# Keeping all normalised tokens on chip and issuing projection, Fourier and output-projection matmuls inside the attention loop

**Profile.** How to read it: one execution, slowest core, us unless ns; L and a number is a source line. 1 busy time by engine, 2 the same in 40 slices (tenths; PEclk the granted TensorE clock), 3 DMA queues, 4 the chain that set the end, 5 groups by cost and what they waited for, 6 DMA issues and landing times.

```text
span 2210.0 us, 36013 instructions; the slowest of 8 cores (2188.3 to 2210.0 us)
## 1 busy us (share of the span) xinstructions
PE 1972.8 (89%) x12489; PEld 1022.0 (46%) x12623; DVE 812.5 (37%) x1903; ACT 917.6 (42%) x1232; POOL 142.1 (6%) x164
## 2 busy tenths in 40 slices
PE   2698879888887888879899999998999999999998
PEld 1454443555454545454444444444444444444443
DVE  3444531353535354554422222222274522222246
ACT  2232313888898988851311011120665411001121
POOL 0000000000000000000221001100022222001100
PEclk9877789999999999989999999999999999999999
DMA  8212015100001000104788116561001488306622
GB/s 186 77 39 77 20 43 165 48 2 1 2 1 20 2 21 21 33 8 153 110 114 116 24 20 77 77 95 49 1 1 30 68 115 114 39 9 77 77 68 105
DMA packets 129790, 127.11 MB, mean 58 GB/s; under 512 B 5073, under 2 KB 110801, under 8 KB 129618
## 3 DMA queue, kind: packets, MB, share of 16 engines
q0 software_dynamic: 107232, 69.22, 23.0%
q1 hardware_dynamic: 22386, 55.59, 8.0%
HBM read 185.61 MB, written 8.39 MB: 88 GB/s over the span
## 4 chain that ended last, share of the span: by engine, by line
PE 80%; DVE 8%; issue 6%; ACT 4%; DMA 2%; DVEq 0%; SPq 0%; ACTq 0%
PE psum L864 14%; PE psum L866 14%; PE psum L884 14%; PE psum L676 11%; PE psum L632 7%; PE psum L488 3%; ACT arena L664 3%; PE psum L463 3%; PE psum L787 2%; PE psum L1023 2%; PE psum L1015 2%; DVE arena L662 2%; DVE arena L695 1%; PE psum L966 1%; DVE arena L419 1%
## 5 line engine op out<-in xcount | busy, mean ns | idle before, releaser
L656 ACT ACTIVATE arena<-psum,arena 128x1024 bf16<-128x1024 f32 x412 | 421.9, 1149 | 31.8 <-PE psum L633 31.2
L676 PE MATMUL psum<-arena 128*128 128x129 bf16 x4096 | 336.8, 227 | 66.7 <-ACT arena L664 50.2
L676 PEld LDWEIGHTS psum<-arena 128*128 128x128 bf16 x4096 | 245.8, 100 | 196.4 <-issue 196.4
L864 PE MATMUL psum<-arena 128*128 128x512 bf16 x1378 | 329.9, 379 | 3.4 <-DVE arena L203 1.8
L866 PE MATMUL psum<-arena 128*128 128x512 bf16 x1380 | 329.8, 379 | 1.5
L870 ACT ACTIVATE arena<-psum 128x512 f32<-128x512 f32 x176 | 104.9, 597 | 495.9 <-PE psum L864 490.2
L884 PE MATMUL psum<-arena 128*128 128x512 bf16 x1379 | 304.2, 379 | 1.5
L871 DVE TENSOR_TENSOR arena<-psum,arena 128x512 bf16<-128x512 f32 x176 | 121.4, 691 | 460.9 <-PE psum L866 455.0
L632 PE MATMUL psum<-arena 64*128 64x512 bf16 x512 | 200.0, 391 | 29.8 <-ACT arena L656 10.1
L662 DVE TENSOR_TENSOR arena<-psum,arena 128x512 f32<-128x512 f32 x200 | 125.7, 685 | 259.4 <-PE psum L633 245.5
L864 PEld LDWEIGHTS psum<-arena 128*128 128x128 bf16 x1408 | 137.6, 98 | 167.2 <-issue 2.0
(11 more groups left out here) (112 smaller groups left out, 1591.8 us busy)
## 6 DMA issues: line engine op xcount, KB each, us to landing
arena<-w POOLq DMA_DIRECT2D x88, 512.0 KB, 7.0
arena<-x SPq DMA_DIRECT2D x14, 1024.0 KB, 6.3
arena<-w POOLq DMA_DIRECT2D x44, 256.0 KB, 8.7
arena<-x SPq DMA_DIRECT2D x20, 512.0 KB, 4.2
arena<-dft SPq DMA_DIRECT2D x8, 1024.0 KB, 10.4
out<-arena SPq DMA_DIRECT2D x16, 512.0 KB, 2.7
arena<-wfo SPq DMA_DIRECT2D x8, 512.0 KB, 4.3
arena<-w_uv POOLq DMA_DIRECT2D x4, 1024.0 KB, 20.2
```

The costliest lines, as they stand in the source:

```text
L656: k.op("act", lambda: nc.scalar.activation(out=Pb[pb], in_=Lq[i], func=AF.Exp, bias=arg, scale=1.0), reads=[LB[i], bconstB], writes=[PB[pb]])
L676: fns.append(lambda m=m, qt=qt, bnk=bnk, j=j: nc.tensor.matmul(Obank[:, bnk, j * 129:(j + 1) * 129], lhsT=Pb[pb][:, m * 512 + qt * 128:m * ...
L864: k.group("pe", [(lambda kk=kk: nc.tensor.matmul(bank(b1), lhsT=w13[sl][:, 0, kk, jj * 128:(jj + 1) * 128], rhs=hnT_[:, kk, ts], start=(kk ...
```

**Starting point.**

| what | value |
|---|---|
| time, median of 3 (lowest to highest) | 2198.88 us (2197.75 to 2200.32) |
| profiled execution: its own time, span of its slowest core | 2211.51 us, 2210.0 us |
| spans of the eight cores | 2188.3 to 2210.0 us |
| mean granted TensorE clock of the cores | 0.956 to 0.969 |
| PE (TensorE matmuls) busy | 1972.8 us, 89% |
| PEld (TensorE weight loads) busy | 1022.0 us, 46% |
| DVE (VectorE) busy | 812.5 us, 37% |
| ACT (ScalarE) busy | 917.6 us, 42% |
| POOL (GpSimd) busy | 142.1 us, 6% |
| DMA traffic | 127.11 MB, mean 58 GB/s |

**Task.**

```python
def even_mixer(h, w_in, w_out, rel_table, lambdas, subln_g, lam_init):
    z = h @ w_in                       # h is normalised; (B, S, 2048)
    zf, zq, zk, zv = split(z, 512)
    f = fourier_mix(zf)                # real part of a 2-D DFT over positions and group channels
    lam = exp(sum(lf[0] * lf[1])) - exp(sum(lf[2] * lf[3])) + lam_init
    a = diff_attention(q, k, v, rel_table, lam, lam_init, subln_g)
    return concatenate([f, a]) @ w_out

def one_block(args):                   # in diff_attention: 4 heads, two maps of 64 channels each
    bias = rel_table[t5_bucket(kpos[None, :] - qpos[:, None])]
    logits = einsum('bqhjd,bkhjd->bhjqk', qi, k)
    p = softmax(logits + bias, axis=-1)
    a = p[:, :, 0] - lam * p[:, :, 1]
    return einsum('bhqk,bkhe->bqhe', a, v)   # then rms_norm over the head's 128 channels
```

**Modification.**

- The normalised, transposed tokens get one 64 KiB buffer per partition for all 4096 tokens. The stage ahead of the loop projects keys, queries and values of heads 0 and 1 only, beside the whole folded Fourier input; transposes of the next group are interleaved with the projections of this one. The barriers up to the end of the output projection go, except the last; buffers that share addresses are tracked one by one.
- The Fourier part over positions, the projections for heads 2 and 3, and the output projection become items of a queue. After each tile of the attention loop `pump` issues some of their matmuls by a credit of 1.72, 0.9 or 2.0 per tile. All items write PSUM bank 7 in the loop, and VectorE empties it. What is left when the loop ends is issued behind it with all banks.
- In the 100 tiles with a varying bias, ScalarE takes the exponential of the logits straight from PSUM, and VectorE multiplies it by the exponential of the bias (taken once per table). The order of the key tiles spreads these tiles over an iteration. A tile's multiplication with the values is issued one tile later than before, and the exponentials have four buffers in place of three.
- The eight accumulators use three PSUM banks in place of four, and the epilogue of an iteration is handed out in small pieces, two per tile. The output projection adds to a residual loaded into place by DMA.

```diff
+        hnT = view(0, [128, 8, S], BF16)
+        KTh = {0: view(64, [128, S], BF16), 1: view(72, [128, S], BF16), 2: view(104.5, [128, S], BF16), 3: view(64, [128, S], BF16)}
...
+        QT01 = view(80, [128, 2, 2048], BF16)
+        Vp = [view(88, [128, 32, 2, 130], BF16), view(116.5, [128, 32, 2, 130], BF16)]
...
+        def do_tr(n):
+            if n >= 32:
+                return
+            tl = tile_of(n)
+            bi = next_bank()
+            bb = bank_bf(bi)
+            k.group("pe", [(lambda kk=kk: nc.tensor.transpose(out=bb[:, kk * 128:(kk + 1) * 128], in_=hn[n % 3][:, kk * 128:(kk + 1) * 128], identity=ident))
+                           for kk in range(8)], reads=[hnB[n % 3], identB], writes=[bankB[bi]])
+            evac(hnT[:, :, tl * 128:(tl + 1) * 128], bb.rearrange("p (a b) -> p a b", a=8), [bankB[bi]], [hnTB[tl]], eng=("act" if n % 2 else "dve"))
+            if n + 2 < 32:
+                if (n + 2) % 4 == 0:
+                    rstd((n + 2) // 4)
+                apply(n + 2)
+                if (n + 2) % 4 == 3 and n // 4 + 2 < 8:
+                    load_x(n // 4 + 2)
...
+            proj_k(0)
+            do_tr(n0)
+            proj_k(1)
+            if g + 2 < 8:
+                squares(g + 2)
+            do_tr(n0 + 1)
+            proj_v(0)
+            do_tr(n0 + 2)
+            proj_v(1)
+            do_tr(n0 + 3)
+            proj_q()
+            if g == 0:
+                fold_wz()
+            proj_z(0)
+            proj_z(1)
+            for a in pairs[g]:
+                if a < 8:
+                    fold2(a)
...
+        def pump(rate, flush=False):
+            fstate["credit"] = min(fstate["credit"] + rate, 4.0)
...
+                    it_["b"] = next_bank() if flush else 7
+                    fstate["cur"], fstate["i"] = it_, 0
+                    k.acquire("pe", reads=it_["rd"], writes=[bankB[it_["b"]]])
+                it_ = fstate["cur"]
+                i, n_ = fstate["i"], len(it_["fns"])
+                m_ = n_ - i if flush else min(n_ - i, max(1, int(fstate["credit"] / it_.get("unit", 1.0))))
+                fns = [(lambda f=f: f(it_["b"])) for f in it_["fns"][i:i + m_]]
+                if not flush:
+                    fstate["credit"] -= m_ * it_.get("unit", 1.0)
+                fstate["i"] = i + m_
+                if fstate["i"] == n_:
+                    k.group("pe", fns, reads=it_["rd"], writes=[bankB[it_["b"]]], acquire=False)
+                    fstate["cur"] = None
+                    it_["fin"](it_["b"])
...
+        def dft_item(c, fi):
+            l0 = (0, 128, 260, 388)[fi]
+            base = 0 if c < 2 else 8
+            ct, st_ = tabs
+            T_ = ct if fi < 2 else st_
+            fns = [(lambda b, a=a: nc.tensor.matmul(bank(b), lhsT=Zf[:, base + a, l0:l0 + 128], rhs=T_[:, a, :], start=(a == 0), stop=False, skip_group_check=True)) for a in range(8)]
...
+        def load_half_b():
...
+        def kq_item(w_, wn, h, dst, dstB, j, scale):
+            fns = [(lambda b, kk=kk: nc.tensor.matmul(bank(b), lhsT=w_[:, kk, :], rhs=hnT[:, kk, j * 512:(j + 1) * 512], start=(kk == 0), stop=(kk == 7))) for kk in range(8)]
+            it_ = mm_item(fns, hnTB[4 * j:4 * j + 4], None)
...
+            it_["fin"] = lambda b: evac(dst[:, j * 512:(j + 1) * 512], bank(b), [bankB[b]], [dstB()[j]], scale=scale, eng="dve")
+            return it_
...
+        fq.append(load_item(load_half_b))
+        fq.append(wait_item(10))
+        for j in range(4):
+            fq.append(kq_item(wq2, "q2", 2, QTh[2], lambda: QTB[2], j, 0.125))
+        for j in range(8):
+            fq.append(kq_item(wk2, "k2", 2, KTh[2], lambda: KTB[2], j, None))
+            fq.append(v_item(2 * j))
+            fq.append(v_item(2 * j + 1))
...
+        def op_item(t, half):
+            hs_ = slice(half * 512, (half + 1) * 512)
+            fns = [(lambda b, kk=kk: nc.tensor.matmul(bank(b), lhsT=(fT[:, kk, t * 128:(t + 1) * 128] if kk < 4 else aT[:, kk - 4, t * 128:(t + 1) * 128]),
...
+            it_["load"] = load
+            it_["fin"] = lambda b: k.op("dve", lambda: nc.vector.tensor_tensor(out=hres[:, t, hs_], in0=bank(b), in1=hres[:, t, hs_], op=ALU.add),
+                                        reads=[bankB[b]], writes=[hB[t][half]])
...
+            if ebB is None:
+                k.op("act", lambda: nc.scalar.activation(out=Pb[pb], in_=Lq[i], func=AF.Exp, bias=bconst[:, col:col + 1], scale=1.0),
+                     reads=LBs + [bconstB], writes=[PB[pb]])
-                    k.op("dve", lambda: nc.vector.tensor_tensor(out=Tb[tb][:, m, :], in0=Lq[i][:, ms], in1=arg, op=ALU.add),
-                         reads=[LB[i], argB], writes=[TB[tb][m]])
-                k.op("act", lambda: nc.scalar.activation(out=Pb[pb], in_=Tb[tb].rearrange("p m q -> p (m q)"), func=AF.Exp),
-                     reads=TB[tb], writes=[PB[pb]])
+                k.op("act", lambda: nc.scalar.activation(out=Tn.rearrange("p m q -> p (m q)"), in_=Lq[i], func=AF.Exp), reads=LBs, writes=[TnB])
+                k.op("dve", lambda: nc.vector.tensor_tensor(out=Pb[pb].rearrange("p (m q) -> p m q", m=2), in0=Tn, in1=eb.unsqueeze(1).to_broadcast([128, 2, 512]), op=ALU.mult),
+                     reads=[TnB, ebB], writes=[PB[pb]])
...
+            def queue_tr():
+                fns = [(lambda b, q_=q_: nc.tensor.transpose(out=bank_bf(b)[:, q_ * 128:(q_ + 1) * 128], in_=a_t[:, q_ * 128:(q_ + 1) * 128], identity=ident)) for q_ in range(4)]
...
+                fq.insert(0, it_)
+                if h == 3:
+                    fq.extend([op_item(t, half) for t in range(4 * qc, 4 * qc + 4) for half in range(2)])
...
+        def rate_of(G):
+            if G < 250:
+                return 1.72
+            if G < 384:
+                return 0.9
+            return 2.0
...
+        for G in range(NG + 1):
+            if G < NG:
...
+                softmax_tile(G)
+                if G + 2 < NG:
...
+                    qk(G + 2)
+            if G >= 1:
+                av(G - 1)
...
+            if G < NG:
+                pump(rate_of(G))
...
+        warm_pe(12)
+        pump(0, flush=True)
+        stY_box = {"ffn0": nt_stats(list(range(0, 8)))}
```

More of the change, by code:

```diff
@@ L24 @@
 class Buf:
[L25 removed]
+    __slots__ = ("name", "w", "r", "sem", "cnt", "key", "over", "lo", "hi")
     def __init__(self, name):
@@ L33, in __init__, with events @@
         self.key = None
+        self.over = ()
+        self.lo = self.hi = 0.0
+    def events(self):
+        evs = [self.w] if self.w is not None else []
+        evs.extend(self.r.values())
+        for o in self.over:
+            evs.extend(o.events())
+        return evs
 class KB:
@@ L44, in __init__, with tile, place, retire @@
         self.load = dict(act=0.0, dve=0.0)
+        self.regions = []
+    def tile(self, name, lo, size):
+        b = Buf(name)
+        b.lo, b.hi = lo, lo + size
+        b.over = [o for o in self.regions if o.lo < b.hi and b.lo < o.hi]
+        self.regions.append(b)
+        return b
+    def place(self, lo, size, bufs):
+        for b in bufs:
+            b.lo, b.hi = lo, lo + size
+        over = [o for o in self.regions if o.lo < lo + size and lo < o.hi]
+        for b in bufs:
+            b.over = over
+        self.regions.extend(bufs)
+        return bufs
+    def retire(self, lo, size):
+        self.regions = [o for o in self.regions if not (lo <= o.lo and o.hi <= lo + size)]
     def _wait(self, e, evs):
@@ L130, in pick, with build @@
         return e
-def build(stage=99, debug=False):
+def build():
     nc = bass.Bass("TRN2", target_bir_lowering=False)
@@ new lines, in build @@
+        QTB = {}
+        QTB[0] = QTB[1] = k.place(80, 8, [Buf("QT") for _ in range(8)])
+        VB = {0: k.place(88, 16.25, [Buf("V") for _ in range(16)])}
+        onesB = [k.tile("ones0", 88, 16.25)]
+        wzTB = k.tile("wzT", 104.5, 8)
+        ZfB = k.place(104.5, 16.125, [Buf("Zf%d" % i) for i in range(16)])
+        rowB = k.tile("rowb", 120.75, 2.5)
+        eoB = [[k.tile("eo", 125 + 4 * i, 4) for _ in range(2)] for i in range(2)]
+        xtB = [[k.tile("xt%d" % i, 133 + 16 * i + 4 * t, 4) for t in range(4)] for i in range(2)]
@@ L389, in build @@
+        wB = dict(k=k.tile("wk", 165, 4), q=k.tile("wq", 169, 4), v=k.tile("wv", 173, 4))
+        WzpB = k.tile("Wzp", 177, 8)
+        gvecB = k.tile("gvec", 185, 4)
+        hnB = [k.tile("hn%d" % i, 189 + 2 * i, 2) for i in range(3)]
+        rawB = [k.tile("raw%d" % i, 195 + i, 1) for i in range(4)]
+        constB = k.tile("fconst", 199, 0.5)
         pairs = [(8, 9)] + [(8 - g, 9 + g) for g in range(1, 7)] + [(0, 1)]
@@ L413, in normA, with rstd @@
+        def rstd(g):
+            st = normY[g]
             normY[g] = (st, newton(st, 4, 1.0 / D))
[L415 to L425, removed]
@@ L437, in fold_wz @@
+        squares(0)
+        rstd(0)
+        apply(0)
+        apply(1)
+        warm_pe(24)
+        do_tr(0)
+        do_tr(1)
+        squares(1)
+        do_tr(2)
```

(167 more changed lines are left out.)

638 lines of the change are left out of this document (272 added, 366 removed).

**Estimate beforehand.** With inserted work, TensorE was taken to bound the attention loop. The terms -105 (projections) - 57 (Fourier) + 46 (loop) - 44 (behind it) = -160 us took 2199 us to 2039 us; predicted 2040 us, range 1985 to 2105 us.

**Effect.** The kernel now needs 4.3% less time.

The kernel takes 2105.53 us (median; 2103.81 to 2106.31), a ratio of 0.9574 with a 95% interval of 0.9555 to 0.9593: 93 us faster. In some executions, whatever the kernel, the cores of a die run at a lower granted clock and the time is longer; every time here is the median of the executions without this. The profiled execution has a span of 2104.1 us on core 7. The profiled execution of before had 2210.0 us, 11 us above its median, so between the two traces the difference is 106 us and not 93.

A forecast was written before the change was run, and what follows sets the result against it.

The forecast's parts named there:

- the terms for what leaves its place: Time removed around the attention loop: projection stage -105 us, Fourier stage -57 us, stretch behind the loop -44 us.
- the waits of TensorE in the attention loop: Attention loop: waits for the single shared bank, for tables and at iteration ends add about 45 us.
- The projection stage: Ahead of the loop: 291 us falls to an estimated 185 us, TensorE's share to about 140 us; -105 us.
- pays for part: Attention loop: bias multiplication takes VectorE out of the logits' path, paying for part of the added time; no separate size.
- The Fourier stage: Between projections and loop, from 315 us to 371.9 us: it moves into the loop, -57 us.
- The loop: Attention loop, 604 us before: 456 us plus 149 us inserted TensorE work, plus about 45 us waits: 650 us, +46 us.
- The case that the prediction made against itself: In-order TensorE queue hides nothing: loop +194 us, projection stage held at 240 us (-51 us), 2241 us; slower 0.03.
- Behind the loop: After the loop: 79 us to 1055 us shrink to epilogue, a quarter of output projection and statistics, about 35 us; -44 us.
- The base: Whole kernel: the forecast's deltas, sum -160 us, were taken off 2199 us, giving 2039 us.
- Hiding: Attention loop: TensorE has little slack, starting the next logits after 0.89 us against ScalarE's 1.02 us per tile.

**Why the prediction missed.**

It said 2040 us, 1985 to 2105, and faster; the time is 2105.5 us, half a microsecond above the range. The direction was right, and so were the terms for what leaves its place, to within 28 us. One term of the sum was mis-sized: the waits of TensorE in the attention loop, put at 45 us, measured 88 us, and TensorE's busy time there was 27 us over as well. The projection stage gained 28 us more than forecast, which by luck hid part of this.

**The main cause of the measured gain** is that the work costs less in the loop than where it stood: the stretch ahead of the attention loop lost 190 us, the loop gained 115 us, and 33 us went behind it. Ahead of the loop TensorE is busy for 148 us less and idle for 42 us less, and it had a granted clock of 0.83 there. In the loop, at 0.97, it is busy for 123.5 us more, and idle for 88 us where it was idle for 96 us before. How much of this the clock makes was not taken apart.

One condition of it was shown: the tiles with a varying bias must not hold up the logits. With the bias added again ahead of the exponential, and everything else kept, the kernel took 2273.0 us: 167 us more than the change and 72 us more than the kernel before. TensorE then stood idle for 167.8 us ahead of the logits matmuls, 16.2 us with the multiplication. The prediction said only that the multiplication takes VectorE out of the path of the logits and "pays for part" of the inserted work. In the kernel before, TensorE waited 50 us for these exponentials; the prediction did not work out what the same addition costs in a loop where VectorE also empties the inserted items and these tiles are spread. Which of these two makes it so much dearer is open, since the old order of the tiles was not tried in the new loop.

**The projection stage** was put at -105 us, from TensorE's share and an estimate for the waits. It lost 133 us (291 to 158). TensorE's idle time ahead of the transposes fell from 75.7 to 18.2 us. With the four transposes of a group in a row again the kernel took 2122.0 us, so the interleaving is worth 17 us; the rest of that fall was not taken apart.

**The Fourier stage** leaving its place was put at -57 us, and is just that: the first logits come about 1 us behind the last matmuls of the projection stage.

**The loop** is the step that failed. It was put at 605 us of TensorE's work and "about 45 us" of waits, 650 us; it lasts 719 us, from 182.1 to 901.2 us. A tile with two inserted matmuls takes the forecast 1.31 us. TensorE's idle time is 88 us, not 45 us. Two causes were shown by taking them away. First, all inserted items share one PSUM bank, and an item started before VectorE had emptied the one before it: 41 us of waits, and with a pause of a tile between items the kernel took 2078.0 us, 27 us less. Second, three residual loads of 2 MB were issued ahead of a 256 KB bias table that ScalarE wanted soon: with the loads spread over later tiles it took 2084.6 us, 21 us less. With both it took 2053.1 us, within the range, with a loop of 667 us. The prediction named the bank and put too little on it; it did not look at which loads are issued together, or what stands behind them in a queue. The other 27 us, busy time beyond 605 us, go with the waits at least in part: with the pause TensorE's busy time fell from 632 to 616 us at the same mean granted clock of 0.97. What makes up the remaining 11 us was not tested.

The case that the prediction made against itself did not come about: it had +194 us for the loop, with half a microsecond of waiting for each item, and the projection stage held at 240 us. The loop gained 115 us and the stage came down to 158 us.

**Behind the loop** -44 us were forecast, down to 35 us, and -33 us came, down to 62 us; 17 us of the old stretch, from 1055 us to the first SwiGLU matmul, had not been counted. 102 inserted matmuls, and not 64, were left over when the loop ended (counted by their weight loads); the 38 more are an estimated 8 us (38 x 0.216). Waits were not the reason: the credit per tile and the tile at which an item enters the queue fix that number, and it is 102 also with the bias added ahead of the exponential, where the loop lasts 888 us, and 104 with the pause, where it lasts 692 us.

**The base.** The rows came from an execution 11 us above the median, and the deltas were taken off the median; between the two traces the change is -106 us. Of the 66 us between forecast and time, the loop is +69, the stage -28, the end +11, the unchanged part +2 and this step from the traces to the medians +12.

**Hiding** work behind the exponentials was not where the gain came from, as the prediction held: TensorE has little slack there. With the Fourier items and 224 units of the projections (400 units of 0.216 us in all) put ahead of the loop again the kernel took 2129.7 us, 24 us more than the change, and 31 us of that stretch were TensorE's waits for loads, which the loop covers. The other items were not put back.

**What to carry to other kernels.**

Keep an engine with a long in-order queue out of the path from one busy engine to the next: with VectorE's addition ahead of the exponential, in place of a multiplication behind it, this kernel took 167 us more, and the additions started late as well as taking their time: some 134 us in all lay between the logits and their start. Work that is issued into a loop from a side queue needs a pause of its own between the last matmul into a shared buffer and the next first one, and the loads that it brings have to be placed one by one among those that the loop waits for. When a loop is almost full, as here, moving work into it gains what the old place wasted, not what the new place hides.

**What the runs showed of the hardware.**

A 256 KB load behind three 2 MB loads and one of 576 KB of the same issuing queue landed after 17.8 us, and in 2.9 us when the 2 MB loads were issued elsewhere. The Trainium skill's page DMA: Bandwidth & Descriptors (Queues, rings and completion order) says that each DMA engine takes descriptors in ring order; both traces agree. After TensorE's 12.1 us stop the next logits matmuls took 0.60 us in place of 0.39 us until 719.6 us, with a granted clock of 0.50 from 713 to 719 us (1.2 GHz in place of 2.4 GHz). Four tiles took 5.85 us from the first logits to those of the fifth, in place of 4 x 0.89 = 3.56 us, so the stop cost an estimated 2.3 us beyond its own length. After the 7.4 us stop that follows, the granted clock was 0.50 again from 729 to 736 us.
